# Eight-core hybrid decoder trunk: scale and shift of the last output stage on ScalarE and GpSimd, last block stored in two halves

## The diff under test

In the last stage VectorE no longer does the last pass (reciprocal times value plus b) for blocks 0 to 7. ScalarE multiplies by the reciprocal, after the deviation of the next block, and GpSimd adds b; the store of the block waits for GpSimd. VectorE's order becomes: residual of b, centring of b-1, reciprocal of b-1. The last block's pass stays on VectorE, in two halves of 512 columns, each with a store of its own. The reciprocal's order is now told by a semaphore of its own (`v_rs`) in all stages.

```diff
@@ -54,6 +54,10 @@
 def blk(f, b):
 
     return 17 * (f // 2) + 8 * (f % 2) + b + 1
+
+
+ENDB = 17 * (DEPTH - 1) + NB[0]
+NBLK = 17 * DEPTH
 
 
 def tile_of(h, b):
@@ -154,14 +158,14 @@
     "p_xr", "p_cc", "p_ch", "p_gc", "p_ga", "p_gx", "p_cb", "p_gr", "p_g1", "p_g2", "p_yr", "p_yc", "p_o",
 
     "a_der", "a_xr", "a_cc", "a_gc", "a_ta", "a_tx", "a_av", "a_ex", "a_mu", "a_sg", "a_s1", "a_s2", "a_sq", "a_sd",
-    "a_xt",
+    "a_xt", "a_sc",
 
     "v_const", "v_c4", "v_xcb", "v_sc", "v_p", "v_u", "v_c3", "v_cb", "v_q", "v_tx", "v_y1", "v_y2", "v_m", "v_v",
-    "v_nm", "v_t", "v_x", "v_order",
-
-    "g_zero", "g_xh", "g_uh", "g_xr", "g_u",
-
-    "d_par", "d_wab", "d_tr0", "d_tr1", "d_wo", "d_st", "d_so", "d_gb",
+    "v_nm", "v_t", "v_rs", "v_x", "v_order",
+
+    "g_zero", "g_xh", "g_uh", "g_xr", "g_u", "g_x",
+
+    "d_par", "d_tail", "d_wab", "d_tr0", "d_tr1", "d_wo", "d_st", "d_so", "d_gb",
 ] + ["d_w%d" % i for i in range(NSLOT)] + ["d_x%d" % i for i in range(5)] + [
     "d_ld%d" % i for i in range(NXV)] + ["d_sv%d" % i for i in range(NXV)]
 
@@ -502,6 +506,12 @@
             for b in range(NB[1]):
                 spread(NF - 1, b)
                 deviation(NF - 1, b)
+                if b:
+                    n = blk(NF - 1, b - 1) - 1
+                    e.wait_ge(S["v_t"], n + 1)
+                    e.wait_ge(S["v_rs"], n + 1)
+                    e.activation(out=XV[:, n % NXV, :], in_=XV[:, n % NXV, :], func=AF.Identity,
+                                 scale=lnS[:, n % 4, 0:1]).then_inc(S["a_sc"], 1)
 
 
         def dve_prog(e):
@@ -555,18 +565,19 @@
             def inverse(f, b):
                 n = blk(f, b) - 1
                 e.wait_ge(S["a_sd"], n + 1)
-                return vo.tick(e.reciprocal(out=lnS[:, n % 4, 0:1], in_=lnS[:, n % 4, 3:4]))
-
-            def shifted(f, b, n_r):
+                e.reciprocal(out=lnS[:, n % 4, 0:1], in_=lnS[:, n % 4, 3:4]).then_inc(S["v_rs"], 1)
+
+            def shifted(f, b):
 
                 n = blk(f, b) - 1
-                e.wait_ge(S["v_order"], n_r)
+                e.wait_ge(S["v_rs"], n + 1)
                 e.wait_ge(S["v_t"], n + 1)
                 e.scalar_tensor_tensor(out=XV[:, n % NXV, :], in0=XV[:, n % NXV, :], scalar=lnS[:, n % 4, 0:1],
                                        in1=GB[:, 1, :], op0=ALU.mult, op1=ALU.add).then_inc(S["v_x"], 1)
 
             def scaled(f, b):
-                shifted(f, b, inverse(f, b))
+                inverse(f, b)
+                shifted(f, b)
 
             for f in range(NF):
                 l, h = divmod(f, 2)
@@ -657,13 +668,13 @@
                                                   op0=ALU.mult))
                     late = c > 0 and projected(f, p)
                     if late:
-                        n_r = inverse(f - 1, p)
+                        inverse(f - 1, p)
                         centred(f - 1, p)
                     e.wait_ge(S["v_order"], n_c)
                     n_c = vo.tick(e.scalar_tensor_tensor(out=V[:, 0:w3], in0=U[:, 1:1 + w3], scalar=par(l, 17, c),
                                                          in1=V[:, 0:w3], op0=ALU.mult, op1=ALU.add))
                     if late:
-                        shifted(f - 1, p, n_r)
+                        shifted(f - 1, p)
                     e.wait_ge(S["v_order"], n_c)
                     e.scalar_tensor_tensor(out=V[:, 0:w3], in0=U[:, 2:2 + w3], scalar=par(l, 18, c), in1=V[:, 0:w3],
                                            op0=ALU.mult, op1=ALU.add).then_inc(S["v_c3"], 1)
@@ -735,12 +746,22 @@
                             merge3(j, t)
                     if projected(f, NCH + j):
                         residual(f - 1, NCH + j)
+
             for b in range(NB[1]):
                 residual(NF - 1, b)
                 if b:
-                    scaled(NF - 1, b - 1)
-                centred(NF - 1, b)
-            scaled(NF - 1, NB[1] - 1)
+                    centred(NF - 1, b - 1)
+                    inverse(NF - 1, b - 1)
+            n = NBLK - 1
+            centred(NF - 1, NB[1] - 1)
+            inverse(NF - 1, NB[1] - 1)
+            e.wait_ge(S["v_rs"], n + 1)
+            e.wait_ge(S["v_t"], n + 1)
+            for z in range(2):
+                e.scalar_tensor_tensor(out=XV[:, n % NXV, z * 512:z * 512 + 512],
+                                       in0=XV[:, n % NXV, z * 512:z * 512 + 512], scalar=lnS[:, n % 4, 0:1],
+                                       in1=GB[:, 1, z * 512:z * 512 + 512], op0=ALU.mult,
+                                       op1=ALU.add).then_inc(S["v_x"], 1)
 
 
         def pool_prog(e):
@@ -827,6 +848,12 @@
                         if j == NCH - 1:
                             load_out(l, j)
 
+            for b in range(NB[1] - 1):
+                n = blk(NF - 1, b) - 1
+                e.wait_ge(S["a_sc"], b + 1)
+                e.tensor_tensor(out=XV[:, n % NXV, :], in0=XV[:, n % NXV, :], in1=GB[:, 1, :],
+                                op=ALU.add).then_inc(S["g_x"], 1)
+
 
         def sp_prog(e):
             def load(n):
@@ -873,7 +900,18 @@
                             e.wait_ge(S["g_xr"], 8 * (l + 1))
                             e.wait_ge(S["g_u"], 8 * (l + 1))
                             e.dma_start(out=stS[:], in_=st_in[l + 1]).then_inc(S["d_st"], 16)
-                    e.wait_ge(S["v_x"], n + 1)
+                    if n < ENDB:
+                        e.wait_ge(S["v_x"], n + 1)
+                    elif n < NBLK - 1:
+                        e.wait_ge(S["g_x"], n - ENDB + 1)
+                    else:
+                        e.wait_ge(S["v_x"], ENDB + 1)
+                        e.dma_start(out=y[b * 128:(b + 1) * 128, 0:512], in_=XV[:, n % NXV, 0:512]).then_inc(
+                            S["d_sv%d" % (n % NXV)], 16)
+                        e.wait_ge(S["v_x"], ENDB + 2)
+                        e.dma_start(out=y[b * 128:(b + 1) * 128, 512:1024], in_=XV[:, n % NXV, 512:1024]).then_inc(
+                            S["d_tail"], 16)
+                        continue
                     dst = xscr if l < DEPTH - 1 else y
                     e.dma_start(out=dst[b * 128:(b + 1) * 128, :], in_=XV[:, n % NXV, :]).then_inc(
                         S["d_sv%d" % (n % NXV)], 16)
@@ -882,6 +920,7 @@
                 if l < DEPTH - 1:
                     e.dma_start(out=GB[:], in_=gb_d[l + 1]).then_inc(S["d_gb"], 16)
             e.wait_ge(S["d_so"], 16 * DEPTH)
+            e.wait_ge(S["d_tail"], 16)
             for s in range(NXV):
                 e.wait_ge(S["d_sv%d" % s], 16 * ((17 * DEPTH - s + NXV - 1) // NXV))
 
```

## The program it belongs to

```python
def _layernorm(x, g, b):
    xf = x.astype(jnp.float32)
    mu = jnp.mean(xf, axis=-1, keepdims=True)
    var = jnp.mean(jnp.square(xf - mu), axis=-1, keepdims=True)
    y = (xf - mu) * lax.rsqrt(var + LN_EPS)
    return (y * g.astype(jnp.float32) + b.astype(jnp.float32)).astype(x.dtype)
...
    m = jax.nn.sigmoid(g_rnn) * y_rnn + jax.nn.sigmoid(g_conv) * y_conv
    out = m @ w_out
    x = _layernorm(ALPHA * x + out, ln_g, ln_b)
```

## Baseline

| | |
|---|---|
| time, median of 3 | 2690.56 us (2689.8 to 2691.44) |
| the profiled execution | 2690.32 us |
| its span on the slowest core | 2688.8 us |
| spans of the eight cores | 2687.4 to 2688.8 us |
| granted TensorE clock, every core | 0.997 to 0.998 |
| busy share of the span: TensorE, VectorE, ScalarE, GpSimd | 99%, 67%, 52%, 18% |

### Profiler output for the unedited kernel

One profiled execution on the slowest core, in us unless ns is written; L12 is line 12 of the kernel. 1 busy time (PEld: TensorE's weight loads), 2 busy tenths in 40 slices (PEclk: granted clock), 3 DMA queues, 4 the chain that ended last, 5 costly groups with the idle time before them and its releaser, 6 DMA issues.

```text
span 2688.8 us, 45291 instructions; the slowest of 8 cores (2687.4 to 2688.8 us)
## 1 busy us (share of the span) xinstructions
PE 2655.3 (99%) x14272; PEld 1393.9 (52%) x14272; DVE 1803.3 (67%) x2361; ACT 1394.1 (52%) x2024; POOL 480.9 (18%) x885
## 2 busy tenths in 40 slices
PE   7999999999999999999999999999999999999997
PEld 3444555565444455556544445555654444555563
DVE  4883489833888359883488736897358862789636
ACT  4771367722666247762366624766237652566422
POOL 2221122111111122211111112121112111221110
PEclk9999999999999999999999999999999999999999
DMA  7966655664667755574456685557446677545543
GB/s 116 152 86 88 89 95 109 109 98 70 108 118 126 123 86 106 103 133 77 67 101 123 127 124 83 110 95 138 68 71 120 105 140 119 87 87 102 105 65 110
DMA packets 178084, 278.13 MB, mean 103 GB/s; under 512 B 67136, under 2 KB 72256, under 8 KB 177344
## 3 DMA queue, kind: packets, MB, share of 16 engines
q0 software_dynamic: 102544, 182.76, 48.4%
q1 hardware_dynamic: 75312, 92.47, 12.2%
HBM read 407.19 MB, written 37.32 MB: 165 GB/s over the span
## 4 chain that ended last, share of the span: by engine, by line
PE 98%; DVE 1%; DMA 1%; issue 0%; POOL 0%; DVEq 0%; POOLq 0%
PE ps L266 88%; PE ps L287 8%; PE ps L273 2%; DMA xb<-xT 1%; DVE XV L565 0%; DVE XV L539 0%; PE ps L275 0%; DVE lnS L558 0%; DVE XV L552 0%; POOL xb L762 0%; POOL wring L755 0%; DVE lnS L543 0%; DVEq L564 0%; DVEq L563 0%; DVEq L542 0%
## 5 line engine op out<-in xcount | busy, mean ns | idle before, releaser
L266 PE MATMUL ps<-xb,wring 128*128 128x384 bf16 (+1 forms) x10240 | 1921.5, 348 | 18.4 <-DMA xb<-xT 18.4
L266 PEld LDWEIGHTS ps<-xb,wring 128*128 128x128 bf16 x10240 | 1002.8, 98 | 905.7 <-issue 24.4
L755 POOL DMA_DIRECT2D wring<-wall x640 | 350.7, 550 | 1656.2 <-PE ps L266 1640.8
L699 DVE SCALAR_TENSOR_TENSOR XC<-XC,ps 128x384 f32<-128x384 f32 (+1 forms) x160 | 97.2, 608 | 435.6 <-PE ps L266 431.6
L475 ACT ACTIVATE XC<-ps,der 128x384 f32<-128x384 f32 (+1 forms) x160 | 98.9, 626 | 530.7 <-PE ps L266 267.6
L432 ACT ACTIVATE SGC<-ps,parT 128x384 f32<-128x384 f32 (+1 forms) x160 | 99.9, 625 | 351.9 <-PE ps L266 351.9
L579 DVE SCALAR_TENSOR_TENSOR XC<-XR,parT,XC 128x1024 f32<-128x1024 bf16 (+1 forms) x192 | 263.3, 1371 | 5.1 <-issue 0.3
L266 PE MATMUL ps<-pb,wring 128*128 128x384 bf16 (+1 forms) x1280 | 259.5, 347 | 0.0
L266 PE MATMUL ps<-qb,wring 128*128 128x384 bf16 (+1 forms) x1280 | 259.5, 347 | 0.0
L287 PE MATMUL ps<-wo,mb 128*128 128x512 bf16 x1088 | 244.5, 379 | 0.4 <-ACT SGC L432 0.2
L708 DVE SCALAR_TENSOR_TENSOR V<-V,ps 128x384 f32<-128x384 f32 (+1 forms) x160 | 97.2, 607 | 135.1 <-PE ps L266 135.1
(11 more groups left out here) (73 smaller groups left out, 2270.7 us busy)
## 6 DMA issues: line engine op xcount, KB each, us to landing
wring<-wall POOLq DMA_DIRECT2D x640, 256.0 KB, 5.1
xscr<-XV SPq DMA_DIRECT2D x51, 512.0 KB, 5.2
XV<-xscr SPq DMA_DIRECT2D x51, 512.0 KB, 6.4
XV<-xin SPq DMA_DIRECT2D x17, 512.0 KB, 6.5
y<-XV SPq DMA_DIRECT2D x17, 512.0 KB, 3.8
wo<-wo_d POOLq DMA_DIRECT2D x32, 256.0 KB, 7.2
GB<-gb_d SPq DMA_DIRECT2D x4, 1024.0 KB, 14.7
xb<-xT POOLq DMA_DIRECT2D x3, 768.0 KB, 10.1
```

The costliest lines, as they stand in the source:

```text
L266: ins = e.matmul(ps[:, bk, 0:N], wring[:, s, k * 128:(k + 1) * 128], src[:, k, o + col:o + col + N], start=(k == 0), stop=(k == NCH - 1))
L699: e.scalar_tensor_tensor(out=XC[:, col:col + N], in0=XC[:, col:col + N], scalar=1.0, in1=ps[:, BANK["yr", f, j, t][0], 0:N], op0=ALU.add, ...
L755: e.dma_start(out=wring[:, n % NSLOT, :], in_=wall[n // NU // 2, n % NU]).then_inc(S["d_w%d" % (n % NSLOT)], 16)
```

## Timing with the edit

The kernel needs nearly the same time, 0.35% more.

The changed kernel takes 2700.1 us (median of 5 runs), against 2691.1 us (6 runs) for the kernel before: ratio 1.0035, 95% interval 1.0024 to 1.0045. That is 9 us more, where 2.9 had been forecast; the time itself lies just inside the range that was given (up to 2700.5). In some executions of each of these kernels one die or both show a lower granted clock and the time is longer; the times compared here leave those out. The profiled execution took 2700.11 us, with a span of 2698.4 us on the slowest core, 9.6 us longer than before; TensorE ends its last matmul at 2673.8, about as before, so all of it lies in the last stage.

What follows compares the result with a forecast made beforehand. VectorE was taken to bound the last stage; later loads start the last block a microsecond later, then add +7.0, half stores +1.0 and 3.1 give 2692.0 against 2688.8, so 2690.6 becomes about 2693.5 us, range 2687.5 to 2700.5.

Steps and rivals of the forecast that it cites:

- its sum: Last stage, slowest core: block 8 at 2680.9, GpSimd's add +7.0, two half stores +1.0, 3.1 to the end: 2692.0 against 2688.8.
- VectorE sets the pace of the last stage before, and the moved pass could free it: Last stage: moving one 1.28 us pass per block off VectorE could alone keep TensorE's pace and gain up to 5.7 us.
- The longer way over add and store to the next load eats the gain: Last stage: store at +7.0, load lands at +13.7 where TensorE is ready at +10.4; blocks 7, 8 a microsecond later.
- The add's length: GpSimd's add per block, shown by no row: bounded by 1.28 to 2.57 us, upper value taken.
- The exclusion kept out of the sum: GpSimd's adds and VectorE's centring passes excluding each other: an add holds the pass for 2.57 us; one chance in three.
- the strongest way to a slower time: Last stage: GpSimd and VectorE exclude each other, time about 2700 us; one chance in three.
- a period of 5.3 us per block: Last stage, if the engines exclude each other: adds start some 0.3 us ahead of centring passes, period about 5.3 us.
- 3.1 us from the last pass to the end: Program's end: the span ends 3.1 us after the last pass, taken over unchanged for the changed kernel.

## Review

### Why the prediction was wrong

**The main cause of the 9 us is GpSimd's add: it shuts VectorE out while it runs, and, coming last, it puts off the end of the program.** Without the adds the kernel took 2688.1 us, against 2691.6 for the kernel before and 2700.1 for the changed one; its last stage (from the first residual pass to the program's end, median of the cores) took 37 to 38 us, against 42.2 and 50.4. An add of 128x1024 takes 2.35 us on GpSimd. VectorE's centring pass, which reads two tensors in SBUF, takes 1.28 us by itself and 3.1 at the median on the slowest core when it meets an add. With the residual inputs loaded early, so that nothing waits for a load, the last stage took 48.2 us; with VectorE's second tensor in PSUM as well, where the two engines do not exclude each other, 41.8 us. That difference, 6.4 us, is the price of the exclusion alone, and the whole times show the same: 2698.0 against 2691.35 us.

The forecast was 2.9 us more, and 9 were measured. On the slowest core its sum ended the program at 2692.0 us, and the program ended at 2698.4. Of these 6.4 us, 1.4 had come about by the start of the last residual pass (2682.26 against 2680.9), 1.7 more by the end of the last add (8.7 us later, against 7.0), and 3.3 between that end and the program's (7.4 us, against 4.1). With VectorE's second tensor in PSUM, so without the exclusion, the first two came out as summed, on the slowest core of that run: the last residual pass 34.7 us after the first (34.3 in the sum, 36.0 in the changed kernel) and the add's end 6.8 us later; the 7.4 us stayed. So the first two are the exclusion's and the third is the drain's. (The sum itself gives 2693.8 us, a little more than the 2693.5 that was stated.)

The prediction's steps, in order:

- **VectorE sets the pace of the last stage before, and the moved pass could free it: right.** Without GpSimd's adds the stage is 4 to 5 us shorter than before, the time about 3.5 us (2688.1 against 2691.6 us; the interval of the ratio is too wide to call that faster).
- **The longer way over add and store to the next load eats the gain: right as a mechanism, and only part of it.** With the exclusion alone taken away, VectorE waits for loads, 9.9 us on the slowest core, and the last residual pass starts 32.4 us after the first (median of the cores); the prediction had 34.3. With the loads made early too it starts after 27.6 us, TensorE's pace. The add's length was put at one to two VectorE passes, up to 2.57 us, and measured 2.35.
- **The exclusion kept out of the sum: the step that failed.** The sum counted a centring pass at its 1.28 us beside an add. That the two exclude each other was named as the strongest way to a slower time, with one chance in three, and should have been the likeliest case. The trace before already had a GpSimd cast that takes 0.22 us at its shortest and 1.45 at the median, and it shows why: where it takes 1.45 us, it stands beside a VectorE pass with two SBUF tensors and ends with it (rows below the list); where it takes 0.23 us (at 2296.75), no VectorE instruction runs. The timing was foreseen as well: the first add starts half a microsecond ahead of the centring pass beside it (2654.12 against 2654.63), and that pass ends 1.1 us after the add ends. The time foreseen for this case, about 2700 us, was met, but partly by luck: it went with a period of 5.3 us per block, where residual passes follow each other at 4.9, and it lacked the drain.
- **"3.1 us from the last pass to the end": the second step that failed.** It held while GpSimd had nothing to do at the end. In the changed kernel GpSimd's closing drain, for which the program waits, begins with its last add and ends 7.2 us after that add; the last store had landed 2.7 us earlier. One memset of 0.1 us, put behind the last pass of the kernel before, made it 4.4 us slower (2696.0 against 2691.6 us) for the same reason. Of the 8.2 us that the last stage grew, 5.6 lie behind the start of its last residual pass: from there to the end it took 8.9 us before, 14.5 in the changed kernel, still 14.2 without the exclusion, and 9.0 to 9.1 without the adds. Had the engines not excluded each other and the loads come early, the change would therefore still have gained nothing: 2691.35 against 2691.61 us.

The last GpSimd cast in the trace of the kernel before, and the VectorE pass beside it:

```profile
2495.24 1.46 DVE L579 SCALAR_TENSOR_TENSOR XC<-XR,parT,XC 128x1200 f32<-128x1200 bf16 x1
2495.32 1.45 POOL L808 CAST U<-stS 128x32 bf16<-128x32 f32 x1
```

The costs do not add up one by one. Over the 41.8 us with neither limit, the exclusion alone cost 6.4 us, the loads alone 4.8 (46.6 us), and both together 8.6 (50.4 us): while VectorE is shut out, the loads land, so the second wait hides behind the first. This is why taking the exclusion away gave only 3.8 us of the stage and 2.7 us of the time back.

The Trainium skill's page "SBUF — State Buffer", section "Who interferes with whom", says that a VectorE instruction with two SBUF inputs contends with a GpSimd instruction that reads SBUF, and that the order of issue decides which of the two waits. The traces agree with the first: a centring pass ends 1.1 us after the add that it met, and with its second tensor in PSUM it takes 1.28 us beside an add. They show both sides waiting: where VectorE came first, the add was stretched from 2.35 to 3.3 us. By the recorded starts alone the order cannot be told (see the last point below).

What stays open: how much the two half stores of the last block gain or cost was not tried by itself.

### What to carry to other kernels

Before a pass is moved from VectorE to GpSimd, look at what VectorE will run beside it: here a pass with two SBUF tensors did not overlap with a GpSimd add, so the two took turns (1.28 us became 3.1), while a pass whose second tensor lay in PSUM did overlap (1.28 us). Count what a longer way to a store does to a load behind it in the same queue and buffer, and expect the second limit to show up only when the first is gone. Near the end of a program GpSimd was the wrong engine: its last add or memset was followed by 7.2 us before the program could end, so to cost nothing it would have to end at least that far ahead of the last store's landing.

### What the hardware showed that I had not expected

- GpSimd's closing drain ends 7.2 us after its last instruction, whether that is an add of 2.34 us (drain 9.56 us) or a memset of 0.10 us (7.29 us). The kernel before had one too. Behind the issue of a transfer it ended 9.9 us after that instruction, so 7.2 us is not its length in every case, and 66 us ahead of the end it cost nothing.
- When an add and a centring pass are recorded as starting 40 ns apart, the pass first (2660.27 and 2660.31 us, with early loads), it is still the add that goes through in 2.35 us while the pass takes 3.47. So the recorded start of that pass is not the moment at which it got its tensors.
